# A low part made ahead of three additions on GpSimd, and a convolution block's first taps two items later on ScalarE

**Profile.** One profiled execution on the slowest core, in us unless ns is written; L12 is line 12 of the kernel. 1 busy time (PEld: TensorE's weight loads), 2 busy tenths in 40 slices (PEclk: granted clock), 3 DMA queues, 4 the chain that ended last, 5 costly groups with the idle time before them and its releaser, 6 DMA issues.

```text
span 906.6 us, 13786 instructions
## 1 busy us (share of the span) xinstructions
PE 849.3 (94%) x5673; PEld 732.8 (81%) x5673; DVE 700.8 (77%) x970; ACT 460.6 (51%) x426; POOL 279.6 (31%) x176
## 2 busy tenths in 40 slices
PE   3899999998998999999999798799999999999996
PEld 3798888898997999899985568688887887777773
DVE  2429999999979988642027867789889998888866
ACT  5352332323258666821212133567767777777755
POOL 5345647745501000023300411103232354421105
PEclk9999999999999999999999898999999999999998
DMA  9987686431221212132456025689999999999962
GB/s 317 344 251 267 215 283 244 161 97 47 93 94 47 94 47 94 47 111 92 168 188 232 30 90 183 219 288 362 362 352 351 366 363 346 349 370 346 334 226 99
DMA packets 76397, 194.23 MB, mean 214 GB/s; under 512 B 7880, under 2 KB 48968, under 8 KB 65950
## 3 DMA queue, kind: packets, MB, share of 16 engines
q1 hardware_dynamic: 71245, 182.19, 56.6%
q0 software_dynamic: 4944, 10.78, 4.4%
q10 hardware_dynamic: 144, 0.38, 0.1%
HBM read 185.41 MB, written 15.95 MB: 222 GB/s over the span
## 4 chain that ended last, share of the span: by engine, by line
PE 38%; DVE 37%; DMA 14%; ACT 5%; issue 4%; SPq 1%; POOL 1%; DVEq 0%; ACTq 0%; POOLq 0%
PE ps L1375 24%; DVE ps L1804 13%; DVE slot_c L2042 8%; DMA ring_a<-in_w_up 7%; DMA ring_a<-in_w_gate 5%; DVE slot_a L2042 3%; ACT slot_c L1120 2%; PE ps L1467 2%; PE ps L1573 2%; PE ps L1335 2%; DMA region_c<-in_w_ada 1%; PE ps L1404 1%; SPq L559 1%; ACT slot_a L1120 1%; DVE region_b L2190 1%
## 5 line engine op out<-in xcount | busy, mean ns | idle before, releaser
L779 POOL TENSOR_TENSOR w_lo<-ring_a,w_hi 128x2048 fp32r<-128x2048 f32 x23 | 105.8, 4598 | 261.4 <-ACT w_hi L973 237.1
L2042 DVE TENSOR_TENSOR slot_c<-ring_a,slot_c 128x2048 fp32r<-128x2048 f32 x72 | 163.9, 2287 | 22.2 <-ACT slot_c L1120 22.0
L1120 ACT ACTIVATE slot_c<-ring_a 128x2048 fp32r<-128x2048 f32 x72 | 137.3, 1916 | 45.1 <-DMA ring_a<-in_w_gate 23.4
L1375 PE MATMUL ps<-hm_hi,w_hi 128*128 128x272 f32 x720 | 151.9, 292 | 4.4 <-ACT region_c L1016 2.4
L1375 PE MATMUL ps<-hm_hi,w_lo 128*128 128x272 f32 x720 | 149.4, 290 | 0.0
L1375 PE MATMUL ps<-hm_lo,w_hi 128*128 128x272 f32 x720 | 148.9, 289 | 0.0
L1804 DVE SCALAR_TENSOR_TENSOR ps<-region_b,rt,ps 128x512 f32<-128x512 f32 x208 | 137.6, 745 | 0.0
L1375 PEld LDWEIGHTS ps<-hm_hi,w_hi 128*128 128x128 f32 x720 | 113.4, 191 | 18.9 <-issue 18.1
L1573 PE MATMUL ps<-slot_c,xgt_hi 128*128 128x512 f32 x384 | 126.2, 399 | 1.7 <-issue 1.0
L1375 PEld LDWEIGHTS ps<-hm_lo,w_hi 128*128 128x128 f32 x720 | 113.8, 190 | 0.0
L1375 PEld LDWEIGHTS ps<-hm_hi,w_lo 128*128 128x128 f32 x720 | 113.4, 190 | 0.0
(11 more groups left out here) (360 smaller groups left out, 1531.0 us busy)
## 6 DMA issues: line engine op xcount, KB each, us to landing
ring_a<-in_w_gate SPq DMA_DIRECT2D x32, 1024.0 KB, 8.1
ring_a<-in_w_up SPq DMA_DIRECT2D x32, 1024.0 KB, 8.3
ring_a<-in_w_down SPq DMA_DIRECT2D x32, 1024.0 KB, 7.2
ring_a<-in_w_in SPq DMA_DIRECT2D x24, 1024.0 KB, 6.2
region_c<-in_w_ada SPq DMA_DIRECT2D x20, 1024.0 KB, 6.0
ring_a<-in_w_conf_o SPq DMA_DIRECT2D x4, 1024.0 KB, 5.1
ring_a<-in_w_lru_o SPq DMA_DIRECT2D x4, 1024.0 KB, 5.1
region_d<-in_w_ada SPq DMA_DIRECT2D x3, 1024.0 KB, 12.7
```

Source lines behind the costliest of these rows:

```text
L779: g.tensor_tensor(w_lo[:, q % 2], raw[split_at[q] % 2], w_hi[:, q % 2].bitcast(F32), ALU.subtract)\
L1120: s_.activation(hi_slot(n), raw_slot(n), ACT.Copy).then_inc(unit_hi, 1)
L1375: ins = mm(ps[:, bank(n) + h, 0:HALF], w[:, q % 2, k, m * P:(m + 1) * P], x[:, k, h * HALF:(h + 1) * HALF], start=(k == 0 and w is w_hi an ...
L2042: v.tensor_tensor(lo_slot(n), raw_slot(n), hi_slot(n).bitcast(F32), ALU.subtract).then_inc(unit_lo, 1)
```

**Timings so far.**

- profiled execution, span: 906.6 us
- timed runs, median (3): 906.62 us, 903.02 to 915.51
- TensorE (PE) busy: 849.3 us, 94%
- VectorE (DVE) busy: 700.8 us, 77%
- ScalarE (ACT) busy: 460.6 us, 51%
- GpSimd (POOL) busy: 279.6 us, 31%
- chain that ended last: PE 38%, DVE 37%, DMA 14%, ACT 5%

**Task.**

```
proj = (rmsnorm(x, g_mix) * (1 + sc1) + sh1) @ w_in + b_in          # 1024 -> 6144
u_lru, gate_lru, conf_a, conf_b, bg_lru, bg_conf = split(proj)
out_a = (rg_lru(causal_dwconv(u_lru, width 4)) * gelu(gate_lru)) @ w_lru_o
glu   = conf_a * sigmoid(conf_b)
dc    = causal_dwconv(glu, width 31)                                # per channel
out_b = silu(layernorm(dc)) @ w_conf_o
x = x + gt1 * ((sigmoid(bg_lru) * out_a + sigmoid(bg_conf) * out_b) @ w_out)
x = x + gt2 * moe(rmsnorm(x, g_ffn) * (1 + sc2) + sh2)              # 16 experts, top 2
y = rmsnorm(x, g_final)
```

**Patch.** GpSimd makes the low part of piece 10 directly behind the fifth block's products, ahead of the additions of blocks 1, 2 and 3 instead of behind them. ScalarE makes the first taps of the last block (7) after the drain of item 24 instead of that of item 22.

```diff
             products(4)
+            split_lo(10)
             for k in range(1, 4):
                 add_block(k)
-            split_lo(10)
             split_lo(11)
             products(5)
             add_block(4)
...
-            taps_after = {6: 1, 8: 2, 10: 3, 13: 4, 17: 5, 20: 6, 22: 7}
+            taps_after = {6: 1, 8: 2, 10: 3, 13: 4, 17: 5, 20: 6, 24: 7}
```

**Forecast.** VectorE's tap sums were taken to bound the kernel from 150 to 254 us, so little of some 8 us saved on TensorE lies on the path. The sum was 0.5 us faster, 906.1 us, range 902.5 to 910.5.

**Outcome.** About level: a run takes 0.49% more time than it did.

The changed kernel takes 914.58 us (median of 21 runs, 908.5 to 922.26), the kernel before 911.21 us in its 21 runs beside them (903.02 to 920.37). The ratio is 1.0049, with a 95% interval of 1.0026 to 1.0072: slower by some 4.5 us (2.4 to 6.6). It is taken over the fast runs alone, and so is not the quotient of the two medians, 1.0037. The kernel before had three runs when the prediction was made, and their median, 906.62 us, lay 4.6 us under that of all 21.

The account below looks back on a forecast made before the run.

Parts of the forecast that it names:

- The stalls go: TensorE ahead of the mean: waits of 1.92 and 2.43 us and slow clock of 2 x 1.8 go, some 8 us.
- The mean's input at 253.04 us: Last block's sum, which the mean needs, stays at 253.04 us against a start at 253.95; the mean gains 0.9 us.
- The clock behind the idle gap: TensorE idles 7 us before the mean; the next item pays 1.8 us of slow clock, variance 0.9 us later.
- a slack of 0.6 us: At the variance behind three items: 0.6 us of slack against its coming 0.9 us later, ahead of VectorE's reciprocal.
- The rival named for a slower time: Behind the idle gap, low clock outlasts a single item, variance 3 us late, time 909.5 us; no chance of its own.

**Why the prediction was wrong.**

The prediction gave 906.1 us, 0.5 us faster than before, in a range of 902.5 to 910.5. Measured were 914.58 us against 911.21, slower by 0.49% (0.26 to 0.72%). Of the 8.5 us of error, 4.6 us are the kernel before, whose median of three runs lay that far under its median of 21; the other 3.9 are the change itself, which came out on the other side.

**The main cause.** The change frees TensorE, ScalarE and GpSimd of waits ahead of the layer norm, and with them gone the path there belongs to VectorE alone. The kernel pays twice: GpSimd, no longer late, works beside VectorE where both read SBUF and slows it by 2.18 us, and TensorE idles 9.24 us ahead of the mean and comes back at half clock (granted 0.50), which costs 1.71 us. The measure for this is where TensorE's last wait for the layer norm's output ends, the restart, counted from VectorE's end of the sixth block: 85.38 us before, 88.18 in the changed kernel, 2.80 us later. With GpSimd's products put behind one more low part and TensorE kept busy up to the mean, and the change otherwise in place, the restart came 3.84 us earlier than in the changed kernel and 1.04 us earlier than in the kernel before, and the ratio to before went from 1.0049 (1.0026 to 1.0072) to 0.9994 (0.9966 to 1.0022).

**The stalls go: right.** TensorE's two waits, for a late low part and for a drain held up behind ScalarE's first taps, were to go. Some 8 us of TensorE's time were to be saved, with the last item ahead of the mean at 246 us. It was drained at 246.41 us, against 254.15.

**The mean's input at 253.04 us: wrong, and the step that failed.** The prediction called VectorE the bound from 150 to 254 us, said that little of the change lies on the path, and held the last block's sum fixed at 253.04 us. By the chain before, VectorE is the bound only up to 208.8 us and TensorE's items from 210.50 to 254.13 us; the sum was ready 0.9 us ahead of the mean, and that was all there was to win. In the changed kernel it came at 255.48 us. VectorE's durations were read as its own, but they depend on what GpSimd does at that moment. The first two tap sums of the seventh and eighth block took 1.2 us instead of 0.75 and the product at line 1798 that opens the eighth block took 0.93 instead of 0.48 us, 2.18 us in all by the last block's end (44.96 against 42.78 us from the end of the sixth). Part of it was covered by the earlier margin, and the mean started 1.38 us later by this count. The trace of the kernel before held the warning: in the fifth and sixth block the same steps took 1.2 us, with GpSimd's products beside them, and in the seventh and eighth 0.75. In the kernel before, with GpSimd's products of the last two blocks moved ahead of two low parts and nothing else changed, VectorE ended 2.14 us later. In the changed kernel with TensorE kept busy up to the mean, so that only the contention was left, the restart was 1.10 us behind that of before. The Trainium skill states it in "SBUF — State Buffer", section "Who interferes with whom": a VectorE instruction with two SBUF inputs contends with a GpSimd instruction that reads SBUF, over a port pair that one of them holds for a whole instruction. The traces agree: 1.2 for 0.75 us with two SBUF inputs, and 17.2 us as before for the 26 steps whose other input is in PSUM. The step at line 1798 has a single tensor input and was slowed too, 0.93 for 0.48 us.

**The clock behind the idle gap: right in kind, wrong in what it meets.** The prediction let the first item behind the mean pay 1.8 us, most of it hidden behind a mean that starts 0.9 us earlier and a slack of 0.6 us. The mean started 1.66 us later, and the mean and the transposes behind it took 3.42 us instead of 1.71 (255.61 to 259.03, against 253.95 to 255.66), at a granted clock of 0.61 in 255 to 260 us; the three items behind them then ran at their old pace. So the variance was drained 3.37 us later (279.27 against 275.90), 1.66 + 1.71. The slack of 0.6 us hid that much: VectorE's reciprocal began 2.78 us later (280.02 against 277.24), where the prediction had between 1.7 earlier and 0.3 later. Behind it 0.30 us more was lost, so the restart came 3.08 us later, 2.80 by the count from the sixth block. With 68 matmuls added to fill the gap the clock stayed at 1.00 and the restart came 1.70 us earlier. The Trainium skill, in "TensorE: Matmul & The Clock Gate", Part 1 on the clock gate, calls half rate the default that activity lifts; the rows agree, 2.15 us for the mean's four matmuls after 9.24 us of idling and 1.18 us with the gap filled.

**The rival named for a slower time**, 909.5 us with a variance 3 us late, came near the measured 3.37 us partly by luck. It had the low clock last longer than a single item; it lasted 3.75 us, less than an item's 6.0, and cost 1.71 us. The other 1.66 us were the late sum, which the rival did not have.

**Which half of the change.** With the earlier low part alone, the restart stayed within 0.12 us of before: TensorE left the first stall and stood 6.2 us in the second, the wait for ScalarE's drain behind the taps. With the later taps alone it came 5.75 us later, worse than with both halves (2.80 us), as a low part of 4.6 us on GpSimd then fell on a block's end, and a 0.24 us VectorE instruction took 2.51 us. The loss comes from the moved taps, and the earlier low part softens it by shifting what GpSimd does when.

**What stays open.** Every restart is read from one profiled execution for each kernel. What supports it is that the last block's end repeats: 42.78 to 42.80 us in the four kernels without contention in the last two blocks, 44.92 to 44.96 in the three with it. The 2.80 us at the restart lie within the interval of the measured loss, 2.4 to 6.6 us; whether the other 1.7 us to its middle are real was not separated, since the stages behind the restart vary by up to 10 us between single executions. The 5.75 us of the taps alone are more than its measured loss (0 to 4.8 us), so later stages or other executions give some of it back; that was not traced.

**What to carry to other kernels.**

Before a wait is removed, look at what the freed engine will run beside: GpSimd work that reads SBUF costs VectorE 0.4 us for each step that reads two tensors from SBUF here, and up to 2.3 us where a long GpSimd instruction meets a short VectorE one, so let GpSimd's work fall on VectorE steps that read PSUM. Time saved on an engine that then waits comes back as idle time, and on TensorE that idle time has a price of its own, 1.7 us here, and 3.0 where GpSimd's products were put later. Compare the same line's duration across all its repetitions in one trace: a step that takes 1.2 us in two blocks and 0.75 in two others shows a contention before any change is made.

**What the runs showed of the hardware.**

A VectorE instruction held up by GpSimd is shown as busy, not as idle: with the later taps alone line 1813, 32 columns wide, took 2.51 us where it takes 0.24, and ended within 0.04 us of GpSimd's instruction. The reduction ahead of it (line 1811, 1.18 us) ran beside the same GpSimd instruction at its usual length. Both sides pay: GpSimd's four products took 3.52 us beside VectorE's two-SBUF steps and 2.6 us beside its PSUM steps.

A longer idle gap did not mean a longer slow stretch: after 9.24 us the matmuls were back at 0.41 us a pair 3.75 us later, and after 6.93 us (the changed kernel with GpSimd's products put later) only 6.2 us later. Gaps of 0.35 and 0.44 us left the mean's four matmuls at 1.16 and 1.18 us, against 2.15 us at the low clock. A stall of 2.43 us was enough for a slow stretch in the kernel before: from 211.4 us a pair took some 0.66 us, and it was back at 0.41 from 214.61 us, 4.1 us after the matmuls had begun again.
